# RMS norms of a two-block network: the inverse root moved from two engines into one activation, on one core

## What was changed

The square root becomes the function `Abs_reciprocal_sqrt`, with the same scale and bias, and VectorE's reciprocal (with the drain behind it in `norm_vector`) is deleted. Ahead of the wait for the sum of squares ScalarE runs the same function on one column of `eps` that holds 1.0, and writes the result to a column that nothing reads; `eps` grows from 5 to 16 columns. The root of another norm, inside the first mixer, stays `Sqrt` with a reciprocal.

```diff
-    eps, _ = place("eps", [P, 5])
+    eps, _ = place("eps", [P, 16])
...
             nc.scalar.activation(xn[:, t, 0:w], h[:, t, c0:T], ACT.Square).then_inc(norm_sq[n], 1)
+        nc.scalar.activation(eps[:, 8 + n:9 + n], eps[:, 3:4], ACT.Abs_reciprocal_sqrt)
         act.wait_ge(norm_sum, n + 1)
-        nc.scalar.activation(ps[:, 3, 0:w], ps[:, 2, 0:w], ACT.Sqrt, bias=eps[:, 0:1], scale=1.0 / D).then_inc(norm_std, 1)
+        nc.scalar.activation(ps[:, 3, 0:w], ps[:, 2, 0:w], ACT.Abs_reciprocal_sqrt, bias=eps[:, 0:1], scale=1.0 / D).then_inc(norm_std, 1)
...
         dve.wait_ge(norm_std, n + 1)
-        nc.vector.reciprocal(ps[:, 3, 0:w], ps[:, 3, 0:w])
-        dve.drain()
         for g in range(4):
...
         dve.wait_ge(norm_std, 1)
-        nc.vector.reciprocal(ps[:, 3, 0:T], ps[:, 3, 0:T])
         dve.wait_ge(rows_turned, 1)
...
         act.wait_ge(masks_made, 1)
+        nc.scalar.activation(eps[:, 8:9], eps[:, 3:4], ACT.Abs_reciprocal_sqrt)
         act.wait_ge(norm_sum, 1)
-        nc.scalar.activation(ps[:, 3, 0:T], ps[:, 3, 0:T], ACT.Sqrt, bias=eps[:, 0:1], scale=1.0 / D).then_inc(norm_std, 1)
+        nc.scalar.activation(ps[:, 3, 0:T], ps[:, 3, 0:T], ACT.Abs_reciprocal_sqrt, bias=eps[:, 0:1], scale=1.0 / D).then_inc(norm_std, 1)
```

## What the kernel has to compute

```python
def rmsnorm(x, g):
    x32 = x.astype(jnp.float32)
    y = x32 * lax.rsqrt(jnp.mean(x32 * x32, axis=-1, keepdims=True) + EPS)
    return (y * g.astype(jnp.float32)).astype(x.dtype)

def first_block(...):
    ...
    for i in range(DEPTH):                       # DEPTH = 2
        hn = rmsnorm(h, norm_mix[i])
        ...                                      # mixer_ab, then mixer_cd
        h = h + mix.astype(h.dtype)
        h = h + conv_ffn(rmsnorm(h, norm_ffn[i]), ffn_w_up[i], ffn_dw[i], ffn_w_down[i]).astype(h.dtype)
    return rmsnorm(h, norm_final)[:, N_META:]

def second_block(x, ...):
    for l in range(DEPTH_2):                     # DEPTH_2 = 1
        h = rmsnorm_2(x, norm_w[l])
        ...
    return rmsnorm_2(x, final_norm_w)
```

## Where the time went without the edit

| what | value |
|---|---|
| median of 3 runs | 3676.69 us (3665.29 to 3703.5) |
| profiled execution, its own time | 3667.59 us |
| profiled execution, span | 3665.9 us |
| TensorE busy | 3512.9 us, 96% |
| VectorE busy | 2311.6 us, 63% |
| ScalarE busy | 1841.2 us, 50% |
| mean bandwidth over the span | 153 GB/s |

### Profiler output for the unedited kernel

The page is one execution under the profiler, slowest core; times in us unless marked ns, Lnnn a source line. Parts: engine busy times, 40 slices in busy tenths (PEclk is TensorE's granted clock), DMA queues, the critical chain, the costliest instruction groups (busy, mean ns, idle before and its releaser), DMA issues.

```text
span 3665.9 us, 76416 instructions
## 1 busy us (share of the span) xinstructions
PE 3512.9 (96%) x29352; PEld 3432.3 (94%) x29352; DVE 2311.6 (63%) x3338; ACT 1841.2 (50%) x2642; POOL 286.9 (8%) x363
## 2 busy tenths in 40 slices
PE   7989899999999899999988999999998999999998
PEld 6989899999999898888888999999997999999998
DVE  5987666656665534666655666566667657756555
ACT  4655455544444534444434555444565456475443
POOL 2761100000000000000003000000022000000000
PEclk9999999999999999999999999999999999999999
DMA  5545566565656544222224666666565656556774
GB/s 158 167 144 162 146 173 179 170 190 173 176 170 176 158 124 115 65 59 59 59 58 138 178 179 179 191 189 181 170 184 139 165 157 171 160 152 187 194 195 138
DMA packets 1103744, 561.77 MB, mean 153 GB/s; under 512 B 23044, under 2 KB 1101462, under 8 KB 1103526
## 3 DMA queue, kind: packets, MB, share of 16 engines
q1 hardware_dynamic: 1102309, 554.58, 53.7%
q0 software_dynamic: 624, 2.13, 0.2%
q10 hardware_dynamic: 608, 2.23, 0.2%
HBM read 556.77 MB, written 2.10 MB: 152 GB/s over the span
## 4 chain that ended last, share of the span: by engine, by line
issue 82%; PE 7%; DVE 5%; POOLq 4%; DVEq 1%; ACT 1%; POOL 1%; DMA 0%; ACTq 0%
PE ps L443 2%; PE ps L444 2%; PE ps L445 2%; DVE w_lo L327 2%; POOLq L489 1%; DVE arena L828 1%; POOLq L904 1%; DVEq L822 1%; POOLq L513 1%; POOL side L516 0%; PE ps L2499 0%; PE ps L2360 0%; DVE arena L2115 0%; PE ps L2509 0%; DMA arena<-x 0%
## 5 line engine op out<-in xcount | busy, mean ns | idle before, releaser
L327 DVE TENSOR_TENSOR w_lo<-raw,w_hi 128x1024 fp32r<-128x1024 f32 (+1 forms) x1136 | 1357.2, 1206 | 805.5 <-ACT w_hi L321 796.2
L321 ACT ACTIVATE w_hi<-raw 128x1024 fp32r<-128x1024 f32 (+1 forms) x1136 | 1139.1, 1014 | 553.0 <-PE ps L361 329.1
L359 PE MATMUL ps<-x_hi,w_hi 128*128 128x272 f32 (+1 forms) x2816 | 805.2, 286 | 17.1 <-DVE x_lo L584 17.0
L361 PE MATMUL ps<-x_hi,w_lo 128*128 128x272 f32 (+1 forms) x2816 | 804.4, 286 | 0.0
L360 PE MATMUL ps<-x_lo,w_hi 128*128 128x272 f32 (+1 forms) x2816 | 804.4, 286 | 0.0
L443 PE MATMUL ps<-x_hi,w_hi 128*128 128x256 f32 (+1 forms) x2640 | 750.0, 284 | 47.9 <-DVE w_lo L327 29.7
L444 PE MATMUL ps<-x_lo,w_hi 128*128 128x256 f32 (+1 forms) x2640 | 741.6, 281 | 0.0
L445 PE MATMUL ps<-x_hi,w_lo 128*128 128x256 f32 (+1 forms) x2640 | 741.4, 281 | 0.0
L359 PEld LDWEIGHTS ps<-x_hi,w_hi 128*128 128x128 f32 x2816 | 536.1, 190 | 18.5 <-issue 18.3
L443 PEld LDWEIGHTS ps<-x_hi,w_hi 128*128 128x128 f32 x2640 | 498.4, 189 | 55.9 <-issue 27.1
L360 PEld LDWEIGHTS ps<-x_lo,w_hi 128*128 128x128 f32 x2816 | 536.2, 190 | 0.0
(11 more groups left out here) (534 smaller groups left out, 4852.4 us busy)
## 6 DMA issues: line engine op xcount, KB each, us to landing
raw<-ffn_w_up SPq DMA_DIRECT2D x352, 512.0 KB, 4.6
raw<-w_in SPq DMA_DIRECT2D x232, 512.0 KB, 3.8
raw<-cd_w_in SPq DMA_DIRECT2D x100, 512.0 KB, 3.8
raw<-ffn_w_down SPq DMA_DIRECT2D x128, 384.0 KB, 3.5
raw<-ab_w_in SPq DMA_DIRECT2D x80, 512.0 KB, 3.9
raw<-ffn_w_down SPq DMA_DIRECT2D x128, 320.0 KB, 3.3
raw<-w_out SPq DMA_DIRECT2D x48, 512.0 KB, 4.3
raw<-ab_w_out SPq DMA_DIRECT2D x32, 512.0 KB, 4.0
```

The lines of the kernel that those rows point to most:

```text
L321: nc.scalar.activation(w_hi[:, j % SLOTS, 0:kt], raw[:, j % RING, 0:kt], ACT.Copy).then_inc(rounded, 1)
L327: nc.vector.tensor_tensor(w_lo[:, j % SLOTS, 0:kt], raw[:, j % RING, 0:kt], w_hi[:, j % SLOTS, 0:kt].bitcast(F32), ALU.subtract).then_inc( ...
L359: nc.tensor.matmul(acc, w_hi[:, j % SLOTS, k, 0:w], mh, start=first, stop=False)
L361: last = nc.tensor.matmul(acc, w_lo[:, j % SLOTS, k, 0:w], mh, start=False, stop=end)
```

## Measured

The edit saved 0.64% of the run time.

| what | before | after |
|---|---|---|
| median | 3676.82 us (20 runs) | 3650.21 us (20 runs) |
| lowest to highest | 3655.94 to 3703.5 us | 3638.42 to 3674.88 us |
| span of the profiled execution | 3665.9 us | 3647.5 us |

The ratio is 0.9936, with a 95% interval of 0.9916 to 0.9955: 23.5 us faster, between 16.5 and 31. (The ratio is not that of the two medians, which would be 0.9928.) On two later occasions, beside other kernels, the same change gave 0.9946 (0.9923 to 0.9969) and 0.9965 (0.9935 to 0.9995). The plain mean of the three ratios is 0.9949, or 19 us.

The account below looks back on a forecast made before the run. TensorE, busy for 96% of the span, bounds the kernel, so savings count only where it stands idle. Four norms (10.5 us) and the start (1.5 us) sum to 12 us, 0.3%: likeliest 3665 us, range 3650 to 3680.

Parts of the forecast that it names:

- the inverse root to be on the path that ends TensorE's idle time: At the norm behind ab_out, load, root and reciprocal lie in TensorE's 8.58 us idle; what leaves this chain leaves the time.
- The reciprocal: In each of four norms, VectorE's reciprocal goes whole with its drain, saving 1.9 us.
- the forecast's assumption on it: At the norms, the new activation lasts as long as Sqrt did.
- The early table load: At four norms, load and dummy activation start as ScalarE passes the meeting, saving 0.6 us, up to 1.1 in the last.
- The start: At the kernel's start, removing the reciprocal (30.43 to 32.3) wins 1.5 us, as needed transposes end at about 30.6.
- More loads inside the loops, the way to a slower kernel: Up-projection loops: one more exposed load in each of 44 iterations adds 56 us, about 3721 us; slower by over 1%: 0.02.

Follow-up runs that it names:

- the short delay: The whole change plus three copies and a drain ahead of VectorE's multiplications in norm 2; ratio 0.9978 to the kernel before, median 3663.54 us.
- the longer delay: The whole change plus six copies and a drain ahead of VectorE's multiplications in norm 2; ratio 0.9966 to the kernel before, median 3661.25 us.

## Review

### Why the prediction was right, and which of its steps was off

The forecast was 3665 us, 12 us less, with a range of 3650 to 3680 and 0.96 for a move within 1%. The median came to 3650.21 us with a ratio of 0.9936, so the direction and the move within 1% were right, and the gain was forecast too small: the time lay only 0.2 us inside the range, which was luck as much as judgement. Two repeats gave 3657.94 and 3656.14 us, ratios of 0.9946 and 0.9965.

**The main cause: TensorE waits less at the norms.** The forecast took the inverse root to be on the path that ends TensorE's idle time. That holds. At norm 1 the gap between TensorE's sum of squares and its next matmul was 8.58 us before and 5.31 us after. Over the four norms behind the stages the idle time ahead of the next matmuls fell by 13.1 us, and the sum of squares of norm 1 stood 1.7 us earlier, which is the share of the start. That makes 14.8 us on the chain; in the two later traces of the same kernel it was 14.4 and 14.5 us. TensorE's whole idle time (span less busy time) says the same: 153.0 us in the kernel before and 153.6 us in its copy with a wider `eps` tile, but 136.5, 137.7 and 136.7 us in the three traces of the change. With the early load alone it was 146.6 us, with the one activation alone 142.5 us.

**The reciprocal, forecast at 1.9 us in each of four norms: right.** With the one activation alone and the table load left where it was, the gap at norm 1 was 6.64 us, 1.94 us less, and the kernel ran at a ratio of 0.9966 (0.994 to 0.9991). The new function took 0.46 us, as Sqrt did, so the forecast's assumption on it held too. (The forecast wrote its four norms as 4 x 2.6 = 10.5; its terms, 7.6 for the reciprocal and 2.9 for the load, do add to 10.5.)

**The early table load, forecast at 0.6 us (1.1 us in the last norm): mis-sized.** With the early load alone the gap at norm 1 was 7.25 us, 1.33 us less. The failed step is that ScalarE would load only once it had passed the meeting, the point between two stages at which every engine waits for the others. The load is an instruction of its own ahead of the dummy activation, and it did not wait for the meeting: it began at 406.90 us, 0.1 us behind ScalarE's previous activation, while GpSimd worked ahead of the meeting until 407.63 and TensorE began its sum at 407.85. Which instruction behind the load waits for the meeting isn't shown, as the dummy activation began right at the load's end. In the kernel before, the load itself waited for the sum of squares: ScalarE stood idle for 1.86 us and the load began 0.08 us after that sum's end. So the whole load left the chain. Against the forecast that is 0.73 us more in each of three norms and 0.23 us in the last, 2.4 us in all; with it the forecast's sum of 12 would be 14.4 us.

**What a load takes.** In every trace here it is 1283 ns, and no more stands on the chain: in the kernel before the load began at 410.34, 0.08 us after the sum's end, took 1.28 us, and the root began at 411.63, right at its end. The Trainium skill's page "ScalarE: Activation LUTs" (What ACT_TABLE_LOAD costs) gives about 1283 ns for a load, and a drain of about 1380 ns beside it for every switch to another set. The trace agrees with the first figure; the drain doesn't show in it.

**The start, forecast at 1.5 us: right for the wait, less sure for the time.** The copies that follow the reciprocal started 2.1 us earlier, of which 0.6 us came from transposes that themselves began earlier, and TensorE's gap before its first weight matmul fell from 7.68 to 6.19 us, 1.49 us. What reached norm 1 was 1.7 us in the first trace and 0.8 and 0.9 us in the other two. Part of it went back to the clock: around the start TensorE was busy for 3.1 us at half clock before and for 6.8 to 8.7 us after.

**More loads inside the loops, the way to a slower kernel: did not come.** The loops' 22 loads at the line that rounds the weights stayed 22, 28.2 us in all. The forecast overlooked that the same loops held 22 more, at the Silu; these stayed 22 too.

**What came on top: the clock, which the forecast left out.** The first measurement, 23.5 us, is more than 14.8 us by 8.7 us. Part of this was no forecast term: where bursts of narrow matmuls in the chunked attention land in time. In the traces of the kernel before and of its copy with a wider tile the granted clock fell to 1.2 GHz twice there and the stage took 102.7 and 102.8 us; in all three traces of the change there was no fall and it took 96.5 to 96.6 us. With the change in place and three small copies put into norm 2 (1.2 us more at TensorE's gap) three falls came back and the stage took 103.2 us; with twice the copies there was none and it took 96.6 us. So in these traces, one for each delay, the place decides and not the length of the wait, and that the change moved the bursts to a good one was chance.

Its share in the mean time is smaller than in the traces. Without the change TensorE was busy at half clock for 73.8 and 77.9 us of the trace, with it for 52.2, 65.8 and 56.2 us: 17.8 us less on average, 13.7 of them in the attention, and half of that, 8.9 us, is what the traces credit to the clock. The stretches of half clock at the four norms got shorter as well, from 58.2 to 44.3 us on average, but in each trace TensorE was busy for only some 20 to 26 us of them, so this saves nothing. All half-clock time together fell from 121.7 to 95.3 us on average, by 26.4 us, which would raise the mean granted clock by 26.4 x 0.5 / 3665 = 0.0036. Over the timed runs it rose only from 0.9845 (35 runs) and 0.9847 (29 runs) to 0.9870, 0.9869 and 0.9868, some 0.0023. Scaled by that, 8.9 us become an estimate of some 6 us that the clock gave back in the mean.

**What stays open.** The three ratios average to 19 us. The chain's 14.8 us lie inside the intervals of two of them, and just outside that of the first (16.5 to 31). Single spans are blurred by the pace of the second block, which takes one of two values 12 us apart. Compared at the same pace, the change makes the span 18.4 and 23.5 us shorter (3647.5 and 3642.4 for 3665.9) and 16.9 us shorter (3661.4 for 3678.3): of this TensorE's idle time makes 15.9 to 16.5 us and its busy time 1.0 to 7.2 us. How much of the remaining 4 us of the mean is the clock and how much is chance of the runs, these measurements don't say. Nor is it secured that the short delay costs time: its median was 7.4 us over that of the change beside it, its ratio 0.0013 or 4.8 us, and the intervals (0.9952 to 1.0004 and 0.9935 to 0.9995) overlap.

### What to carry to other kernels

When a load or another set-up instruction is to hide behind a wait, look in the trace where it really starts. Here a dummy activation ahead of the wait let the load run as soon as the engine was free, even before the meeting that stands ahead of it in the program, and took the full 1.3 us off the chain at each norm. Price such a change by the gap of the bottleneck engine, stage by stage; halves measured alone added exactly there (1.33 + 1.94 = 3.27 us), while single spans of one and the same work differed by 12 us. A shift of one or two us can also move later work into or out of a fall of the clock, so one pair of traces can credit a change with us that it doesn't earn in the mean.

### What the runs showed of the hardware that was not expected

- The granted clock fell while TensorE was busy all the time. From 1296 to 1416 us the engine was busy for 120.00 us in each of these traces, and the mean granted clock was 0.94 in the kernel before, 1.00 in the kernel after, and 0.91 in the change with three small copies in norm 2 (columns: busy us and instructions of TensorE, its weight loads, VectorE, ScalarE and GpSimd, then granted clock, DMA share, GB/s):

```profile
1296.00:1416.00 120.00, 120.00 (x881) 114.54 (x880) 42.37 (x53) 40.64 (x60) 0.00 (x0) 0.94 0.44 119
```

```profile
1296.00:1416.00 120.00, 120.00 (x925) 114.79 (x924) 42.27 (x51) 45.15 (x64) 0.00 (x0) 1.00 0.47 127
```

```profile
1296.00:1416.00 120.00, 120.00 (x864) 115.41 (x863) 39.71 (x49) 40.53 (x59) 0.00 (x0) 0.91 0.43 118
```

  Each fall began inside a burst of matmuls with 64 or 16 columns. The Trainium skill's page "TensorE: Matmul & The Clock Gate" (Part 1: The HAM clock gate) says that the gate's watch is free-running and "doesn't reset when your kernel starts". The traces agree so far that the same burst meets a fall or not by its place in time: started at 1301.4 it did, at 1302.1 and at 1300.9 it didn't.

- The second block runs at one of two paces, at a granted clock of 1.00 in both. From 3300 to 3600 us TensorE started 2619 to 2628 matmuls in four of the nine traces (the kernel before, two of the change, one of the change with the longer delay) and 2523 to 2529 in the other five. Kernels with the same instructions showed both. TensorE's busy time over the whole trace differs by 12 us between them (3512.9 us in the kernel before, 3524.7 us in its copy with a wider `eps` tile). The cause was not looked for, and no run shows how much of the spread of some 40 us between the timed runs of one kernel it makes.
